# Six norms handled in two halves of the tokens, from the last residual tile to the first products

## The diff under test

For six norms of the second network, the last residual tile is added to x in two operations of 256 tokens each, with a semaphore for the first. Its square, the sum of squares (the second half into another bank), the inverse root and the first normed tile with its shift and rounding are also issued in two halves. In the five of them that are followed by products, the four matmuls on tile 0 become eight: four on the first 256 tokens, then four on the others. Tiles 1 to 7 and all other stages are as before.

```diff
--- before
+++ after
@@ -603,8 +605,9 @@
 
 
 
-            def __init__(self, updated, with_ctx, buffers, banks=(6, 7), last=(1, 1), by_part=False, freed=None, moved=None, taken=0):
-                self.taken = taken
+            def __init__(self, updated, with_ctx, buffers, banks=(6, 7), last=(1, 1), by_part=False, freed=None, moved=None, taken=0, halves=False):
+                self.taken, self.halves = taken, halves
+                self.b_half = half_updated.reserve(halves), half_squared.reserve(halves), half_summed.reserve(halves)
                 self.updated, self.buffers, self.banks, self.freed, self.moved = updated, buffers, banks, freed, moved
                 self.parts = token_parts(with_ctx)
                 self.direct = [KT - last[w] for _, _, w in self.parts]
@@ -634,9 +637,15 @@
             def one(self, eng, k, w):
                 a, b, _ = self.parts[w]
                 nb = len(self.buffers[w])
-                self.updated(eng, k, w)
                 if k >= nb:
                     eng.wait_ge(square_added.sem, self.b_added + self.added[max(1, k - nb), w] + 1)
+                if self.halves and k == KT - 1:
+                    eng.wait_ge(half_updated.sem, self.b_half[0] + 1)
+                    nc.scalar.activation(self.square(k, w)[:, 0, :], Xv[:, k, 0:b // 2], ACT.Square).then_inc(half_squared.sem, 1)
+                    self.updated(eng, k, w)
+                    nc.scalar.activation(self.square(k, w)[:, 1, :], Xv[:, k, b // 2:b], ACT.Square).then_inc(square_ready.sem, 1)
+                    return
+                self.updated(eng, k, w)
                 src = Xv[:, k, a:b]
                 if len(self.square(k, w).shape) == 3:
                     src = src.rearrange("p (x t) -> p x t", x=2)
@@ -662,6 +671,16 @@
                 for a, b, w in self.parts:
                     eng.wait_ge(square_added.sem, self.b_added + self.added[self.direct[w] - 1, w] + 1)
                     out = bank[self.banks[w]][:, 0:b - a]
+                    if self.halves:
+                        mid = b // 2
+                        late = bank[self.banks[1]][:, mid:b]
+                        nc.tensor.matmul(out[:, 0:mid], ones, self.total[w][:, 0:mid], start=True, stop=False)
+                        nc.tensor.matmul(late, ones, self.total[w][:, mid:b], start=True, stop=False)
+                        eng.wait_ge(half_squared.sem, self.b_half[1] + 1)
+                        nc.tensor.matmul(out[:, 0:mid], ones, self.square(KT - 1, w)[:, 0, :], start=False, stop=True).then_inc(half_summed.sem, 1)
+                        eng.wait_ge(square_ready.sem, self.b_ready + self.place[KT - 1, w] + 1)
+                        nc.tensor.matmul(late, ones, self.square(KT - 1, w)[:, 1, :], start=False, stop=True).then_inc(squares_summed.sem, 1)
+                        return
                     nc.tensor.matmul(out, ones, self.total[w], start=True, stop=False)
                     for k in range(self.direct[w], KT):
                         eng.wait_ge(square_ready.sem, self.b_ready + self.place[k, w] + 1)
@@ -694,9 +716,15 @@
                 if weights:
                     weights[1](eng, 0)
                     weights[1](eng, 1)
-                if squares is not None:
+                if halves:
+                    by = coef[:, 0:1] if shift is not None else weight[:, 0:1]
+                    eng.wait_ge(half_root.sem, b_hr + 1)
+                    nc.vector.scalar_tensor_tensor(at(0, 0, mid), Xv[:, 0, 0:mid], by, rb[:, 0:mid], ALU.mult, ALU.mult).then_inc(half_normed.sem, 1)
                     eng.wait_ge(root_ready.sem, root + 1)
-                for k in range(KT):
+                    nc.vector.scalar_tensor_tensor(at(0, mid, end), Xv[:, 0, mid:end], by, rb[:, mid:end], ALU.mult, ALU.mult).then_inc(norm_ready.sem, 1)
+                elif squares is not None:
+                    eng.wait_ge(root_ready.sem, root + 1)
+                for k in range(1 if halves else 0, KT):
                     for a, b, w in parts:
                         by = coef[:, 8 * w + k:8 * w + k + 1] if shift is not None else weight[:, k:k + 1]
                         ins = nc.vector.scalar_tensor_tensor(at(k, a, b), Xv[:, k, a:b], by, rb[:, a:b], ALU.mult, ALU.mult)
@@ -718,11 +746,22 @@
             def sca(eng):
                 if squares is not None:
                     squares.sca(eng, split_first)
+                    if halves:
+                        eng.wait_ge(half_summed.sem, squares.b_half[2] + 1)
+                        inverse_root(eng, [(rb[:, 0:mid], bank[squares.banks[0]][:, 0:mid])], rb[:, 0:mid], D).then_inc(half_root.sem, 1)
                     eng.wait_ge(squares_summed.sem, squares.b_sum + 1)
-                    inverse_root(eng, [(rb[:, a:b], bank[squares.banks[w]][:, 0:b - a]) for a, b, w in parts], rb[:, 0:end], D).then_inc(root_ready.sem, 1)
+                    if halves:
+                        inverse_root(eng, [(rb[:, mid:end], bank[squares.banks[1]][:, mid:end])], rb[:, mid:end], D).then_inc(root_ready.sem, 1)
+                    else:
+                        inverse_root(eng, [(rb[:, a:b], bank[squares.banks[w]][:, 0:b - a]) for a, b, w in parts], rb[:, 0:end], D).then_inc(root_ready.sem, 1)
                 else:
                     split_first(eng)
-                for k in range(KT if shift is not None else 0):
+                if halves and shift is not None:
+                    eng.wait_ge(half_normed.sem, b_hn + 1)
+                    nc.scalar.activation(split[1][0](0, 0, mid), at(0, 0, mid), ACT.Identity, bias=mcol(0, shift)).then_inc(half_high.sem, 1)
+                    eng.wait_ge(norm_ready.sem, ready + 1)
+                    nc.scalar.activation(split[1][0](0, mid, end), at(0, mid, end), ACT.Identity, bias=mcol(0, shift)).then_inc(tile_high.sem, 1)
+                for k in range(1 if halves else 0, KT if shift is not None else 0):
                     eng.wait_ge(norm_ready.sem, ready + k + 1)
                     for a, b, w in parts:
                         dst = split[1][0](k, a, b) if split else at(k, a, b)
@@ -751,7 +790,16 @@
 
 
             halves = [weights[3](eng, j) for j in range(2)]
+            split = len(normed) > 2 and normed[2] is not None
             for k in range(KT):
+                if k == 0 and split:
+                    for x in range(2):
+                        eng.wait_ge(*((tile_high.sem, normed[0] + 1) if x else (half_high.sem, normed[2] + 1)))
+                        for j in range(2):
+                            for z in range(2):
+                                nc.tensor.matmul(out(j, 0)[:, NLAT // 2 * x:NLAT // 2 * (x + 1)], halves[j][z][:, 0:P], src[1][0](0, NLAT // 2 * x, NLAT // 2 * (x + 1)),
+                                                 start=(x == 0 and z == 0), stop=False)
+                    continue
                 eng.wait_ge(tile_high.sem, normed[0] + k + 1)
                 for j in range(2):
                     for z in range(2):
@@ -1016,7 +1064,11 @@
                         split_low(eng, j + 2)
                     eng.wait_ge(tile_used, g0 + j + 1)
                     for a, e, w in parts:
-                        ins = nc.vector.scalar_tensor_tensor(Xv[:, j, a:e], bank[2 * (j % 2) + w][:, 0:e - a], gate(w, j),
+                        if squares.halves and j == KT - 1:
+                            nc.vector.scalar_tensor_tensor(Xv[:, j, 0:e // 2], bank[2 * (j % 2)][:, 0:e // 2], gate(w, j),
+                                                           Xv[:, j, 0:e // 2], ALU.mult, ALU.add).then_inc(half_updated.sem, 1)
+                            a = e // 2
+                        ins = nc.vector.scalar_tensor_tensor(Xv[:, j, a:e], bank[2 * (j % 2) + w][:, a % NLAT:a % NLAT + e - a], gate(w, j),
                                                              Xv[:, j, a:e], ALU.mult, ALU.add)
                     ins.then_inc(dve_freed.sem, 1)
             stage(tensor=ten, scalar=sca, vector=vec)
@@ -2259,7 +2311,11 @@
 
                 def out(j):
                     eng.wait_ge(tile_used, tile_out(j))
-                    nc.vector.scalar_tensor_tensor(Xv[:, j, 0:NLAT], bank[4 + j % 2][:, :], coef[:, 16 + j:17 + j], Xv[:, j, 0:NLAT],
+                    a = NLAT // 2 if squares.halves and j == KT - 1 else 0
+                    if a:
+                        nc.vector.scalar_tensor_tensor(Xv[:, j, 0:a], bank[4 + j % 2][:, 0:a], coef[:, 16 + j:17 + j], Xv[:, j, 0:a],
+                                                       ALU.mult, ALU.add).then_inc(half_updated.sem, 1)
+                    nc.vector.scalar_tensor_tensor(Xv[:, j, a:NLAT], bank[4 + j % 2][:, a:NLAT], coef[:, 16 + j:17 + j], Xv[:, j, a:NLAT],
                                                    ALU.mult, ALU.add).then_inc(dve_freed.sem, 1)
                 if beside is not None:
                     beside[0].finish(eng)
@@ the six places where a norm's squares are set up (three in each of two layers) @@
```

(15 more changed lines are left out.)

## What the kernel has to compute

```python
def rms_norm(x, g):
    xf = x.astype(jnp.float32)
    y = xf * lax.rsqrt(jnp.mean(xf * xf, axis=-1, keepdims=True) + EPS)
    return (y * g.astype(jnp.float32)).astype(x.dtype)

def modulate(h, shift, scale):
    return h * (1 + scale[:, None, :]) + shift[:, None, :]

def swiglu(h, w_in, w_out):
    g, u = jnp.split(h @ w_in, 2, axis=-1)
    return (jax.nn.silu(g) * u) @ w_out

def second_block(x, c, ...):
    ...
    for layer in range(DEPTH):
        if layer == N_A_LAYERS:
            k_sh, v_sh, F_sh = shared_kv(x, c_act, ...)
        ...
        h = modulate(rms_norm(x, norm_g[layer, 0]), sh1, sc1)
        x = x + 0.5 * g1[:, None, :] * swiglu(h, ffn_w_in[layer, 0], ffn_w_out[layer, 0])
        h = modulate(rms_norm(x, norm_g[layer, 1]), sh2, sc2)
        if layer < N_A_LAYERS:
            mix = diff_attention(h, ...)
        else:
            mix = forgetting_attention(h, ..., k_sh, v_sh, F_sh)
        x = x + g2[:, None, :] * mix
        h = modulate(rms_norm(x, norm_g[layer, 2]), sh3, sc3)
        x = x + 0.5 * g3[:, None, :] * swiglu(h, ffn_w_in[layer, 1], ffn_w_out[layer, 1])
    return rms_norm(x, final_g)
```

## The kernel as it stood

| | |
|---|---|
| time, median of 3 runs | 4107.25 us (4100.72 to 4109.1) |
| profiled execution: time, span | 4097.74 us, 4095.9 us |
| TensorE matmul busy | 3755.3 us, 92% of the span |
| VectorE, ScalarE busy | 2400.5 us (59%), 1796.5 us (44%) |
| mean granted TensorE clock | 0.934 of full speed |
| chain that ended last | PE 84%, DVE 8%, ACT 5%, issue 2%, DMA 1% |

### Its profile

How to read it: one execution, slowest core, us unless ns; L and a number is a source line. 1 busy time by engine, 2 the same in 40 slices (tenths; PEclk the granted TensorE clock), 3 DMA queues, 4 the chain that set the end, 5 groups by cost and what they waited for, 6 DMA issues and landing times.

```text
span 4095.9 us, 52824 instructions
## 1 busy us (share of the span) xinstructions
PE 3755.3 (92%) x19920; PEld 2895.2 (71%) x19920; DVE 2400.5 (59%) x3434; ACT 1796.5 (44%) x2906; POOL 294.5 (7%) x378
## 2 busy tenths in 40 slices
PE   8998787998999677999999998899999999889998
PEld 7885466666787445555787776688777878657877
DVE  7865845886875775887775326566333332464332
ACT  3335733887423753786322326522233222463222
POOL 0110001100210001000221000011000000000001
PEclk9999577999999758999999999999999999999999
DMA  7551013997554003997685320177323222302222
GB/s 271 181 159 52 2 52 105 350 369 274 191 189 130 1 32 109 348 362 271 220 270 188 108 93 21 58 249 235 120 94 123 93 98 98 149 17 90 95 93 77
DMA packets 165546, 618.37 MB, mean 151 GB/s; under 512 B 18316, under 2 KB 20917, under 8 KB 164165
## 3 DMA queue, kind: packets, MB, share of 16 engines
q1 hardware_dynamic: 118384, 433.15, 30.2%
q0 software_dynamic: 40672, 147.61, 11.5%
q10 hardware_dynamic: 6262, 34.45, 2.2%
HBM read 595.94 MB, written 16.31 MB: 149 GB/s over the span
## 4 chain that ended last, share of the span: by engine, by line
PE 84%; DVE 8%; ACT 5%; issue 2%; DMA 1%; ACTq 0%; SPq 0%; DVEq 0%; POOL 0%; POOLq 0%
PE psum L2212 23%; PE psum L2225 12%; PE psum L828 12%; PE psum L1980 8%; PE psum L913 5%; PE psum L1999 4%; PE psum L983 4%; PE psum L759 3%; PE psum L1201 1%; PE psum L1211 1%; PE psum L765 1%; DVE spare L1307 1%; PE psum L1479 1%; ACT PB L1263 1%; PE psum L1936 1%
## 5 line engine op out<-in xcount | busy, mean ns | idle before, releaser
L781 ACT CAST small_r<-ring 128x1024 fp32r<-128x1024 f32 x280 | 292.6, 1048 | 1127.2 <-PE psum L828 336.1
L785 DVE TENSOR_TENSOR ring_r<-ring,small_r 128x1024 fp32r<-128x1024 f32 x280 | 342.2, 1225 | 749.8 <-ACT small_r L781 749.5
L781 ACT CAST PB_r<-ring 128x1024 fp32r<-128x1024 f32 x328 | 340.8, 1051 | 537.3 <-PE psum L2212 327.9
L785 DVE TENSOR_TENSOR ring_r<-ring,PB_r 128x1024 fp32r<-128x1024 f32 x328 | 395.1, 1222 | 217.9 <-ACT PB_r L781 216.5
L2212 PE MATMUL psum<-H_r,ring_r 128*128 128x512 f32 x1344 | 335.2, 391 | 0.0
L2212 PE MATMUL psum<-H_r,small_r 128*128 128x512 f32 x1344 | 327.7, 396 | 0.0
L2212 PE MATMUL psum<-H_r,PB_r 128*128 128x512 f32 x1344 | 318.3, 389 | 0.0
L2212 PEld LDWEIGHTS psum<-H_r,small_r 128*128 128x128 f32 x1344 | 253.0, 188 | 60.8
L2212 PEld LDWEIGHTS psum<-H_r,ring_r 128*128 128x128 f32 x1344 | 252.2, 188 | 55.2
L2212 PEld LDWEIGHTS psum<-H_r,PB_r 128*128 128x128 f32 x1344 | 252.3, 188 | 53.2
L828 PE MATMUL psum<-H_r,small_r 128*128 128x512 f32 (+1 forms) x1040 | 275.3, 368 | 0.1
(11 more groups left out here) (397 smaller groups left out, 6971.5 us busy)
## 6 DMA issues: line engine op xcount, KB each, us to landing
ring<-wtile SPq DMA_DIRECT2D x800, 512.0 KB, 5.0
spare<-wmod POOLq DMA_DIRECT2D x97, 512.0 KB, 4.9
H<-wmod POOLq DMA_DIRECT2D x48, 512.0 KB, 4.6
PB<-wmod POOLq DMA_DIRECT2D x48, 512.0 KB, 4.5
X<-wmod POOLq DMA_DIRECT2D x47, 512.0 KB, 5.0
h_rows<-PB POOLq DMA_DIRECT2D x10, 512.0 KB, 3.6
PB<-wmod SPq DMA_DIRECT2D x4, 1024.0 KB, 15.4
PB<-wshift SPq DMA_DIRECT2D x4, 1024.0 KB, 17.5
```

The lines of the kernel that those rows point to most:

```text
L781: nc.scalar.copy(high(j), slot(g0 + j)).then_inc(high_ready.sem, 1)
L785: nc.vector.tensor_tensor(low(g0 + j), slot(g0 + j), high(j).bitcast(F32), ALU.subtract).then_inc(low_ready.sem, 1)
```

## Expected

The prediction took TensorE to bound the kernel (84% of the chain): 4.5 us from five norms plus 0.6 us from the last, 5.1 us, against 1.5 us for loads, net about 3.6 us less, 4103.6 us, between 4096 and 4110.

## Timing with the edit

Run time stayed within half a per cent, down by 0.35%.

The changed kernel took 4093.06 us (median of 12 runs, 4074.69 to 4101.64) against 4101.6 us for the kernel before (12 runs, 4088.23 to 4112.65). The ratio is 0.9965, 95% interval 0.995 to 0.9981: 7.8 to 20.5 us less. The profiled execution of the changed kernel has a span of 4093.1 us at a mean granted clock of 0.933, against 4095.9 us and 0.934 before; TensorE's busy time hardly moved (3754.9 us against 3755.3).

A forecast was written before the change was run, and what follows sets the result against it.

The forecast's parts named there:

- the step on the clock: First products after the norms: a shorter gap might keep the clock up, some 6 to 8 us more; outside the sum.
- VectorE's two weight splits cap the earlier start at 0.9 us: Norms with products: splits queued ahead end 3.6 us after the start, so TensorE starts 0.9 us earlier, not 2.5.
- The last norm gains 0.6 us: Last norm, no split ahead and no products behind: some 0.6 us less.
- Weight loads bind the half products, 0.3 us per norm: First tile in five norms: four more products and loads each cost 0.3 us per norm, 1.5 us in all.
- The 0.16 us that the forecast set against the load: First tile: half of a 0.32 us product, compared with a 0.33 us load, so loads may bind.
- A product that starts 0.9 us earlier ends the stretch 0.9 us earlier: Five norms with products: the 0.9 us earlier start counted in full as time saved, 4.5 us in all.

## Looking back

### Why the prediction was wrong

The prediction said 4103.6 us (4096 to 4110), 3.6 us less than its starting point of 4107.25 us. Measured were 4093.06 us and a ratio of 0.9965, 7.8 to 20.5 us less. Of the 10.5 us between forecast and result, 5.7 us are the starting point: a median of three runs, where twelve runs of the same kernel gave 4101.6 us. The other 4.9 us are the size of the gain.

**The main cause.** The first products of the next stage start 1.0 us earlier, and they pay much less for TensorE's low clock. From the last residual operation to the first product of the third output tile, the five norms with products took 91.43 us before and 85.39 us after, 6.0 us less; in two more traces of the changed kernel it was 85.57 and 84.82 us. The last norm ended 0.73 us earlier. With the clock held at 2.4 GHz in both kernels by idle matmuls in the wait, the same five stretches took 84.75 and 83.21 us, one trace each. So 1.5 of the 6.0 us are gained at the full clock; the other 4.5 us are a smaller cost of the low clock: 91.43 - 84.75 = 6.7 us before, 85.39 - 83.21 = 2.2 us after. With all halves kept but the first product put back to 5.65 us behind the last residual operation, the five took 93.70 us, all with a low-clock part, and the kernel's ratio to the one before was 1.0013 (1.0001 to 1.0025). The gain thus comes from the earlier start, and not from the halves by themselves; how much of it follows from the start alone and how much from where the low clock happened to fall is less certain (the step on the clock, below).

**Step by step.**

- *VectorE's two weight splits cap the earlier start at 0.9 us.* Right: the norm began right behind them, 3.50 us after the last residual operation began (4.01 us before), and the first product at 4.66 instead of 5.67 us; in one norm of five only 0.64 us earlier (5.02 instead of 5.66 us), as a small VectorE operation ahead of the splits came 0.35 us late.
- *The last norm gains 0.6 us.* Right: 0.73 us.
- *Weight loads bind the half products, 0.3 us per norm.* Wrong, the term was zero as far as the traces show. At the low clock half products followed each other every 0.21 us, half of a whole product's 0.43 us, while each load lasted 0.33 us and ran beside the product ahead of it. The 0.16 us that the forecast set against the load was half of a mean over both levels of the clock. With the first tile's products left whole, no norm ended 0.3 us earlier. The Trainium skill ("TensorE: Matmul & The Clock Gate", section "Architectural detail: the array is 16× 32×32, not 1× 128×128") says that TensorE's queue can pull weight loads ahead of matmuls in flight; the overlap in this trace agrees.
- *A product that starts 0.9 us earlier ends the stretch 0.9 us earlier.* Wrong at both levels of the clock. At 2.4 GHz TensorE itself ended the stretch before the change, after 16.95 us. After it, the chain of waits runs through VectorE's norm operations and low parts until 2.4 us before the end, 16.58 us: 0.4 us are left of the 1.0 us, and nothing in the norm whose VectorE operation came late (16.94 us). Where the products begin at 1.2 GHz TensorE ends the stretch, and the low-clock part cost 1.3 to 2.4 us before (18.23 to 19.38 us against 16.95) but 0.6 to 0.9 us after (17.16, 17.44 and 17.33 against 16.58, 16.55 and 16.58).
- *The clock is a side chance that could take 6 to 8 us more.* This is the step that failed worst: the size of the clock's whole cost was right (6.7 us), but the forecast took all of it or none, and put none into the sum; 4.5 us of it went. Two things made the cost smaller. First, there was less low clock: from the lengths and clocks of the windows, an estimated 17 us of the five stretches before and 10 us after. Second, the same low clock costs less behind an earlier start. In the changed kernel, stretches with a low-clock part began the last pass, on the low parts of the normed tiles, 1.0 to 1.2 us later than with idle matmuls, but ended only 0.6 to 0.9 us later, because at the full clock TensorE waits there for VectorE. In the kernel before, that pass began 1.3 to 2.5 us later and the stretch ended 1.3 to 2.4 us later.

Whether the shorter wait is what made the low clock rarer is not settled. Keeping TensorE busy in the wait did keep the clock up: with the idle matmuls none of ten stretches had a low-clock part. The length of the wait by itself does not sort them. With 2.5 us idle it was 8 of 12 stretches, with 2.84 us none of 3 (all in the changed kernel's three traces), with the first tile's products whole (2.9 to 3.2 us) 3 of 5, with 3.07 us (the kernel before) 4 of 5, with 3.47 us (the start put back) 5 of 5. In each trace of the changed kernel the second and the fourth norm had a low-clock part, and the third, with the longest wait, had none. The Trainium skill ("TensorE: Matmul & The Clock Gate", section "HAM oscillation — how this bites in real kernels") describes a kernel in which a wait of about 3 to 5 us for a transfer ahead of each burst of matmuls makes every burst start at the low clock. Here, behind waits of 2.5 to 3.5 us, 20 of 30 stretches had a low-clock part. The Trainium skill ("TensorE: Matmul & The Clock Gate", section "What's actually happening") says that the number of slow matmuls at the start of a kernel differs between runs of the same kernel; inside this kernel, the first of the five norms had a low-clock part in one trace of the changed kernel and none in two others.

**The rest of the measured gain.** The traces account for 6.8 us, a ratio of 0.9983. Three timings of the same changed kernel gave 0.9965 (0.995 to 0.9981), 0.9987 (0.9973 to 1.0) and 0.9978 (0.9964 to 0.9992); 0.9983 lies within the second and third and just outside the first. Stages that the diff doesn't touch vary by more than the change: in the eight traces of these kernels, the first of the six norms began between 2317.06 and 2341.88 us, with the same instructions ahead of it, and in the first pair of traces the whole span fell by only 2.8 us. A run's time goes with its mean granted clock. Over 58 runs of the kernel before and 36 of the changed kernel, with one line fitted to both (2.75 us per 0.001 of clock), the changed kernel is 4.4 us faster at equal clock, with a standard error of 0.9 us. The other 4.0 us of the 8.4 us between the two means go with a mean clock that is 0.0014 higher. The lost low-clock time of the five stretches, 7 us of some 4090, makes about 0.0008 of that, worth some 2.2 us, an estimate; with the 4.4 us that is close to the 6.8 us of the traces. Whether the rest of the higher clock is chance or the change also helps elsewhere by a few us stays open.

### What to carry to other kernels

Where TensorE waits in a serial chain, price a shorter wait by two paths: what the engine behind it (here VectorE's tile operations) allows at the full clock, and what the low clock at the start of the products costs. Read the granted clock of each such stretch and count its expected cost into the sum. The two paths overlap: where another engine ends the stretch at the full clock, TensorE's spare time there takes up part of what the low clock costs. Idle matmuls in the wait show in one run how much of a stretch is clock.

### What the runs showed of the hardware

- Three idle matmuls of 512 columns behind the sum of squares, whose result nothing reads, cut TensorE's idle time ahead of the first product from 3.07 to 0.50 us. They kept the granted clock at 1.00 in all five stretches of the kernel before and left its chain at 5.66 to 5.67 us.
- Products of 256 columns followed each other every 0.21 us at the low clock and every 0.12 us at the full clock, with loads of 0.33 and 0.19 us beside them, as these rows of the changed kernel's norm at 3018 us show:

```profile
3023.80 0.28 PE L800 MATMUL psum<-H_r,small_r 128*128 128x256 f32 x1
3023.80 0.19 PEld L800 LDWEIGHTS psum<-H_r,ring_r 128*128 128x128 f32 x1
...
3023.92 0.28 PE L800 MATMUL psum<-H_r,ring_r 128*128 128x256 f32 x1
```
